# Six products of a half block in another order: high weights first, low weights last, with two waits

### What does this kernel compute?

```python
proj = h @ w_in[l]
...
a = jax.nn.gelu(jnp.einsum('chkd,cd->chk', expert_u[ec], hc).astype(jnp.float32))
w = (gc * a).astype(hc.dtype)
return jnp.einsum('chk,chkd->cd', w, expert_v[ec])
...
proj = h @ w_in
```

### What was edited?

In the projections (`gemm_chunk`) and in the second table (`expert_v`) the six products of a half block are issued in another order. The four that read `hi` come first, for both tiles of tokens, after a wait on `hi_ready`; the two that read `lo` come last, after a wait on `lo_ready`. The number and size of the products, the banks, and the release of the half block are the same. The first table (`w_u`) and the projection `w_qp` have a form of their own and are not touched.

```diff
--- before.py
+++ after.py
@@ -590,19 +590,20 @@
                         first_wait(q)
                     h_, l_ = hi[b % SPLIT_SLOTS], lo[b % SPLIT_SLOTS]
                     for kk in range(2):
-                        if i is None:
-                            pe.wait_ge(lo_ready, 2 * b + kk + 1)
-                        else:
-                            pe.wait_ge(lo_ready, i * (2 * body * nb) + (2 * b + kk + 1))
+                        there = 2 * b + kk + 1 if i is None else i * (2 * body * nb) + (2 * b + kk + 1)
                         k = 2 * home(name, q) + kk
                         s = slice(kk * width, kk * width + width)
                         first, last = q == 0 and kk == 0, q == nb - 1 and kk == 1
+                        acc = [bank[2 * (g % 2) + t][:, 0:width] for t in range(2)]
+                        xh = [xt_hi[:, k, t * P:t * P + P] for t in range(2)]
+                        xl = [xt_lo[:, k, t * P:t * P + P] for t in range(2)]
+                        pe.wait_ge(hi_ready, there)
                         for t in range(2):
-                            acc = bank[2 * (g % 2) + t][:, 0:width]
-                            xh, xl = xt_hi[:, k, t * P:t * P + P], xt_lo[:, k, t * P:t * P + P]
-                            pe.matmul(acc, xh, h_[:, s], start=first, stop=False)
-                            pe.matmul(acc, xh, l_[:, s], start=False, stop=False)
-                            mm = pe.matmul(acc, xl, h_[:, s], start=False, stop=last)
+                            pe.matmul(acc[t], xh[t], h_[:, s], start=first, stop=False)
+                            pe.matmul(acc[t], xl[t], h_[:, s], start=False, stop=False)
+                        pe.wait_ge(lo_ready, there)
+                        for t in range(2):
+                            mm = pe.matmul(acc[t], xh[t], l_[:, s], start=False, stop=last)
                         if width == W:
                             mm.then_inc(block_used, 1)
                     if width < W:
@@ -890,18 +891,21 @@
                     if q == 0:
                         pe.wait_ge(wlo_ready, j + 1 if i is None else i * 2 + (j + 1))
                     h_, l_ = hi[b % 2], lo[b % 2]
+                    wh = [w_hi[j % 2][:, t * P:t * P + P] for t in range(2)]
+                    wl = [w_lo[j % 2][:, t * P:t * P + P] for t in range(2)]
                     for n in range(2):
-                        there = 2 * b + n + 1
-                        pe.wait_ge(lo_ready, there if i is None else i * 8 + there)
+                        there = 2 * b + n + 1 if i is None else i * 8 + (2 * b + n + 1)
+                        acc = [bank[4 * t + 2 * q + n][:, :] for t in range(2)]
+                        s = slice(n * W, n * W + W)
+                        pe.wait_ge(hi_ready, there)
                         if first and q == 1 and n == 0:
                             pe.wait_ge(added, N_EXPERT_TILES)
                         for t in range(2):
-                            wh, wl = w_hi[j % 2][:, t * P:t * P + P], w_lo[j % 2][:, t * P:t * P + P]
-                            acc = bank[4 * t + 2 * q + n][:, :]
-                            s = slice(n * W, n * W + W)
-                            pe.matmul(acc, wh, h_[:, s], start=first, stop=False)
-                            pe.matmul(acc, wh, l_[:, s], start=False, stop=False)
-                            mm = pe.matmul(acc, wl, h_[:, s], start=False, stop=last)
+                            pe.matmul(acc[t], wh[t], h_[:, s], start=first, stop=False)
+                            pe.matmul(acc[t], wl[t], h_[:, s], start=False, stop=False)
+                        pe.wait_ge(lo_ready, there)
+                        for t in range(2):
+                            mm = pe.matmul(acc[t], wh[t], l_[:, s], start=False, stop=last)
                         mm.then_inc(block_used, 1)
 
             pe.wait_ge(score_out, 8)
```

### What does the profiler show before the change?

The page is one execution under the profiler, slowest core; times in us unless marked ns, Lnnn a source line. Parts: engine busy times, 40 slices in busy tenths (PEclk is TensorE's granted clock), DMA queues, the critical chain, the costliest instruction groups (busy, mean ns, idle before and its releaser), DMA issues.

```text
span 3049.0 us, 45687 instructions
## 1 busy us (share of the span) xinstructions
PE 3019.8 (99%) x14774; PEld 2518.6 (83%) x14774; DVE 2104.6 (69%) x4141; ACT 1603.7 (53%) x2956; POOL 478.9 (16%) x335
## 2 busy tenths in 40 slices
PE   8999999999999999999999999999999999999999
PEld 7888887788888888888888888888878888887887
DVE  5568777766888888766666666666665776678865
ACT  5445564554555555555555555555564445556654
POOL 0000000000087777770000000000000000000000
PEclk9999999999999999999999999999999999999999
DMA  7877554566577777776666666666566556654355
GB/s 239 258 255 240 178 166 139 179 188 203 179 187 187 187 187 187 187 186 192 229 213 214 209 208 214 206 219 215 187 188 194 181 161 192 194 180 131 119 159 180
DMA packets 198303, 588.01 MB, mean 193 GB/s; under 512 B 54689, under 2 KB 55329, under 8 KB 197137
## 3 DMA queue, kind: packets, MB, share of 16 engines
q1 hardware_dynamic: 149920, 539.82, 56.8%
q0 software_dynamic: 47936, 46.06, 7.8%
q10 hardware_dynamic: 304, 0.30, 0.0%
HBM read 565.00 MB, written 21.10 MB: 192 GB/s over the span
## 4 chain that ended last, share of the span: by engine, by line
PE 94%; DVE 4%; DMA 1%; issue 1%; ACT 1%; SPq 0%; DVEq 0%; ACTq 0%
PE bank L832 18%; PE bank L603 13%; PE bank L605 13%; PE bank L604 13%; PE bank L833 9%; PE bank L902 8%; PE bank L903 8%; PE bank L904 8%; PE bank L573 1%; DVE lo L1504 1%; PE bank L668 1%; PE bank L680 0%; DVE nmax L1673 0%; DMA raw<-in_w_narrow 0%; DMA raw<-in_w_att 0%
## 5 line engine op out<-in xcount | busy, mean ns | idle before, releaser
L1065 ACT ACTIVATE hi<-raw 128x512 fp32r<-128x512 f32 (+1 forms) x2042 | 1284.6, 632 | 1347.9 <-PE bank L605 617.3
L1504 DVE TENSOR_TENSOR lo<-raw,hi 128x512 fp32r<-128x512 f32 (+1 forms) x2042 | 1388.6, 692 | 806.0 <-ACT hi L1065 772.0
L832 PE MATMUL bank<-xt,hi 128*128 128x512 f32 x2304 | 813.6, 398 | 0.1
L603 PE MATMUL bank<-hi,xt 128*128 128x512 f32 (+1 forms) x1924 | 767.9, 399 | 8.1 <-DVE lo L1504 7.9
L605 PE MATMUL bank<-hi,xt 128*128 128x512 f32 (+1 forms) x1924 | 750.0, 390 | 0.0
L604 PE MATMUL bank<-lo,xt 128*128 128x512 f32 (+1 forms) x1924 | 747.9, 389 | 0.0
L833 PE MATMUL bank<-xt,lo 128*128 128x256 f32 x2304 | 646.5, 281 | 0.0
L832 PEld LDWEIGHTS bank<-xt,hi 128*128 128x128 f32 x2304 | 432.8, 188 | 107.3 <-issue 0.4
L456 POOL DMA_INDIRECT gates_scratch<-picked,place x256 | 421.9, 1648 | 270.5 <-DVE picked L2034 164.6
L833 PEld LDWEIGHTS bank<-xt,lo 128*128 128x128 f32 x2304 | 435.1, 189 | 0.0
L603 PEld LDWEIGHTS bank<-hi,xt 128*128 128x128 f32 x1924 | 362.6, 188 | 83.6 <-issue 9.9
(11 more groups left out here) (224 smaller groups left out, 1552.4 us busy)
## 6 DMA issues: line engine op xcount, KB each, us to landing
raw<-in_w_u SPq DMA_DIRECT2D x256, 512.0 KB
raw<-in_w_v SPq DMA_DIRECT2D x256, 512.0 KB
raw<-in_w_ein SPq DMA_DIRECT2D x128, 512.0 KB
raw<-in_w_oin SPq DMA_DIRECT2D x72, 512.0 KB
raw<-in_w_att SPq DMA_DIRECT2D x64, 512.0 KB
raw<-in_w_gate SPq DMA_DIRECT2D x64, 512.0 KB
gates_scratch<-u_low POOLq DMA_DIRECT2D x16, 1024.0 KB, 7.4
raw<-in_w_out SPq DMA_DIRECT2D x32, 512.0 KB
```

Of the source, the lines that this page charges most:

```text
L603: pe.matmul(acc, xh, h_[:, s], start=first, stop=False)
L832: pe.matmul(acc[:, :], h_[:, s], xt[:, tile].rearrange("p w t -> p (w t)"), start=first, stop=False)
L1065: act.activation(hi[d][:, c], raw[s][:, c], ACT.Copy).then_inc(hi_ready, 2 // parts)
L1504: dve.tensor_tensor(lo[d][:, c], raw[s][:, c], hi[d][:, c].bitcast(F32), ALU.subtract)\
```

### How fast was the old version?

| what | value |
|---|---|
| median of three runs | 3052.89 us (3052.17 to 3053.32) |
| profiled execution, its own time | 3050.78 us |
| its span | 3049.0 us |
| TensorE matmul busy | 3019.8 us (99%), 14774 matmuls |
| VectorE busy | 2104.6 us (69%) |
| ScalarE busy | 1603.7 us (53%) |
| chain that ended last | TensorE 94%, VectorE 4%, DMA 1%, issue 1%, ScalarE 1% |

### What was expected?

The prediction took TensorE to bound the kernel everywhere the change acts. Shortened waits would save near 6 us; with backlogs set against this and smaller delays mostly expected to stay, it booked 5 us net: 3048 us, range 3039 to 3057.

### Faster or slower?

Change in run time: -0.25%.

| | before | after |
|---|---|---|
| median, us | 3052.89 (3052.17 to 3053.97, 9 runs) | 3044.73 (3042.08 to 3047.35, 9 runs) |
| profiled execution, its own time | 3050.78 | 3045.64 |
| its span | 3049.0 | 3043.8 |
| TensorE busy, idle in the span | 3019.8, 29.2 | 3019.1, 24.7 |
| instructions | 45687 | 45687 |

The kernel became faster: ratio 0.9975 with a 95% interval of 0.9967 to 0.9984, or 8.2 us by the medians.

A forecast was written before the change was run, and what follows sets the result against it.

The forecast's parts named there:

- TensorE bounds the kernel: Everywhere the change acts; a steady stretch of projections starts 3 x 293 products in 200 us, one every 0.228 us.
- nearly all half blocks gain nothing: The low part is ready in good time there, so the change only reorders equal work: six products, six weight loads.
- the second table gains nothing: Second table: its products idle for 1.3 us in all, for issue and never for VectorE.
- the second wait hides: In each half block the added wait is met beforehand and should hide behind queued products.
- The 5 ns that each extra wait might have cost: A cost of 5 ns at each of the 1474 extra waits would end at 3055 us.
- alternating banks and weights might cost 5 ns a product: Strongest way to be slower: 5772 projection products at the second table's pace, 29 us added, about 3077 us.
- a late low part costs up to 0.9 us less: Where VectorE is busy beside the projections, four products, 0.91 us, can run before the low part is needed.
- the caution about a backlog: Where VectorE has a backlog, an earlier TensorE only waits again at the next half block.
- The twelve listed waits: Waits for the low part, 7.9 us; each shortened by at most 0.9 us, leaving about 2 us, saving near 6 us.
- the delays that the list of waits doesn't show: Smaller delays hidden in product durations: 17 us over 1924 first products, much of it expected to stay.
- The mean of 399 ns: First product's average against 390 ns for the last; 9 ns x 1924 = 17 us, much expected from hand-over.
- The chances: Whole kernel: 0.38 for faster by over 0.2%, 0.47 for within 0.2%, 0.15 for slower.

### Why was the prediction right, and where its sum was off?

The main cause: in the few stretches where VectorE does norms and rotations beside the projections, and at the very start, TensorE stood still until the low part of a half block had been made. With the high products first it works on four products (0.91 us) in that time. TensorE's waits for the low part fell from 7.9 us in 12 places to 0.8 us in 2, with one wait of 2.2 us left for the high part, and the kernel from 3052.89 to 3044.73 us. On the chip of the experiments, where the kernel before took 3052.3 us, the new order with one common wait for the low part took 3052.1 us, so the cause is that products go ahead of that wait, and not their order. With only two products ahead of the wait the kernel took 3046.9 us there, with four, in the projections alone, 3045.5 us.

- That TensorE bounds the kernel and that nearly all half blocks gain nothing was right. The starts of the products, the k-th of one trace against the k-th of the other, keep a constant distance from 544 to 2230 us.
- That the second table gains nothing was right: changed alone it left the kernel at 3052.5 against 3052.3 us, and its trace gains nothing there.
- That the second wait hides was right, and it is even less than that: the count of instructions is 45687 with and without it, as it stands on a weight load that was there already. The 5 ns that each extra wait might have cost did not come: by product starts after is 2.8 us ahead at 1500 us and at 2200 us alike, with the 512 extra waits of the second table between.
- That alternating banks and weights might cost 5 ns a product did not happen: the steady stretch has 295 first products in 200 us against 293. The Trainium skill, TensorE: Matmul & The Clock Gate, section "Back-to-back issue gap", says that in a stream of weight loads and products both set the spacing, and gives some 131 ns for 512 columns there and some 216 ns for an isolated gap. This trace has 228 ns from start to start with a weight load for each, at the full granted clock, in the old order as in the new: above both figures, and here the measurement decides.
- That a late low part costs up to 0.9 us less was right for the first wait of a backlog and not for those behind it, and the caution about a backlog was right too. Where VectorE took 3.45 us per block for three blocks, the delays went from 1.07, 0.61 and 0.60 us to 0.15, 0.55 and 0.60 us. Subtracting 0.9 us from each wait would have promised 2.1 us; 1.0 us came. Two products ahead in place of four gave 0.5 us there.
- The twelve listed waits were booked at 6 us, and 1 us was taken off for backlogs. By product starts their places gained 5.7 us, and 0.6 us was lost again near 2754 us, where TensorE, ahead by then, waited at transposes for VectorE: 5.1 us net, but not in every part as booked. The longest wait, 2.7 us at 16.6 us, gave 0.4 us and not 0.9, since the high part came late as well (2.2 us of wait for it are left), and 0.5 us at 59 us came from a weight block that arrived early, which is luck.
- The term that was too small is the delays that the list of waits doesn't show. Nothing was booked for them, and they gave 1.9 us. Between 418 and 457 us, where the list has one wait of 0.3 us, the products gain 1.2 us; at 2234 us 0.3 us, near 2247 us 0.4 us, and at three chunk starts from 2514 us 0.5 us. Such delays show as a weight load that waits, 0.46 us of idle time ahead of it at 456.8 us, while the product has no idle time listed. The mean of 399 ns could not show them: it is 399 ns after the change as well, and what makes the 9 ns is open.
- That leaves the booked 5 us against 8.2 us measured. In the traces it is 5.1 us net at the listed places and 1.9 us elsewhere, less 1.5 us for a stretch at half clock that only after has: about 5.4 us by product starts, 5.1 us by the own times of the two profiled executions. The other 3.0 us lie between these executions and the medians: that of before was 2.1 us quicker than its median, that of after 0.9 us slower. Why is not settled.
- The chances leaned to the wrong side. The kernel became 0.27% faster; faster by over 0.2% had been given 0.38, less than the 0.47 for a change within 0.2%, and the time of 3044.73 us is 3.3 us below the 3048 us forecast.

The way to read such a case is that of the Trainium skill, Perfetto Trace Analysis, section "Optimization Strategy": find the gaps on the bounding engine and what releases them, then let that dependency start sooner or end faster. Here the low part was made no faster (3.45 us per block in both traces); what did not need it moved ahead of the wait instead, and TensorE's idle time fell by 4.5 us (29.2 to 24.7 us) at the same amount of work.

### What carries over to other kernels?

When an operand is made in two steps and the later one is used by a part of the products, put the products that need only the first step ahead and wait for the second where it is needed; on TensorE this cost no instruction and no time here. It gains only where the maker of the later part is late and that of the first is not, and at most the work put ahead. In the one backlog that was followed wait by wait the gain came once, for within it the slower engine kept its period; and an engine that runs ahead can meet the same slower engine at its next wait and lose a part again, 0.6 of 0.9 us in one place here. So count the stretches of lateness and not the waits, and compare product starts of two traces one by one, since small delays do not stand in the list of waits.

### What did the runs show of the hardware?

TensorE's granted clock fell to half for 3.4 us in the attention stretch (536.2 to 539.7 us in after) in the profiled runs of after and of the change in the second table alone, and not in those of before, of the change in the projections alone, of the new order with one wait, or of two products ahead in place of four. TensorE's timeline by stretches of 5 us (busy, count, clock), first before, then after:

```profile
530.00:535.00 5.00, 4.88 (x38) 1.00 0.01 3
535.00:540.00 5.00, 2.79 (x21) 1.00 0.00 2
540.00:545.00 5.00, 4.10 (x32) 1.00 0.00 0
```
```profile
530.00:535.00 5.00, 3.50 (x26) 1.00 0.00 2
535.00:540.00 5.00, 4.31 (x24) 0.66 0.00 0
540.00:545.00 5.00, 4.10 (x23) 1.00 0.42 95
```

After is 4.4 us ahead here, so its stretch from 530 us holds work that before does from 534.4 us. TensorE was busy for 3.50 of the 5 us from 530 us in after, and for 2.79 of the 5 us from 535 us in before, the same thin place; after then fell to 1.2 GHz, before kept 2.4 GHz. By product starts the fall cost 1.5 us, and 1.5 us too in the run of the second table alone. Since a variant with the projections' gain kept its clock and one without that gain lost it, the change alone does not decide it; what does was not tried.

The start of the kernel varies as well. Every trace has a stretch at half clock between 15 and 23 us; it lasts 3.4 us in four of them and 6.8 us in the runs of two products ahead and of the second table alone.
